# Row sums of squares of x tiles 1 and 2 taken from the transposed rows; two loads of the memory tokens issued after two weight pieces

## The chip, the cores and the metric

The kernel runs on all 8 cores of one Trainium2 chip, two dies of four cores. Each core computes the layer's output for its own 128 of the 1024 frames, and for that it works through keys and values of all 1024 frames itself; nothing is exchanged between cores. The metric is the device time in microseconds of the slowest core.

## The reference

One encoder layer with three groups of attention heads that share one input projection. What matters here:

```python
h = RMSNorm(x)                               # mean of x*x over 2048 features, per frame
a_q, a_k, a_v, a_gate, b_cq, b_ckv, b_kr, b_gate, m_q, m_gate = split(h @ w_in)
out_a = window attention (16 heads, 2 key heads, rotary) * silu(a_gate)
out_b = latent attention: keys and values are (rms_norm(b_ckv) @ b_w_kv_up), all 1024 frames * silu(b_gate)
out_m = attention over 256 memory tokens: (rms_norm(mem) @ m_w_kv) * silu(m_gate)
y = x + concat(out_a, out_b, out_m) @ w_o
```

The sum of squares of every frame (for the RMS norm of `x`) is what the change touches. All is float32; each product is made as three matmuls of operands that are split into a high part (`_hi`) and the rest (`_lo`).

## The kernel before

**Tiles.** `x` is cut into 8 tiles t of 128 frames, in an order of the core's own: tile 0 is its own frames, tile 1 its neighbour's. A tile comes transposed (features on partitions) in two halves of 128x1024, `x_raw`; three buffers hold them. ScalarE copies a half to `x_hi` (`x_high`), VectorE subtracts (`x_low`) and puts `x_lo` in the place of `x_raw`. TensorE multiplies both by the weights `kvr` for the latent and the rotary key (48 matmuls for a tile, 24 for a half), and two steps behind it the tile's latent is turned (`turn_latent`, L1477), multiplied up to keys and values (`up`), normed and turned (`turn_keys`, L1488).

**Weight pieces.** The rest of the weights comes as a stream of pieces n of 128x1024 (512 KB). A piece is loaded (`load_w`, L496), copied to `w_hi` (`high`, L694), subtracted to `w_lo` (`low`, L1058) and used by TensorE in 6 matmuls. The first 39 pieces are spread over tiles 2 to 7 by the tables `EARLY` (in the middle of a tile) and `LATE` (at its end): pieces 0 to 3 stand behind tile 2, pieces 4 to 6 in the middle of tile 3, 7 to 9 at its end, 10 to 12 in the middle of tile 4, and 35 to 38 behind tile 7. From piece 39 on (`XEND`) a second list sets the places; pieces 39 to 42 are followed by pieces for the memory tokens. Six raw buffers are used in turn at first, so that the load of piece n+6 waits until TensorE has used piece n (`w_used`).

**Sums of squares.** For tile 0 ScalarE squares the transposed halves (`own_square`) into the two buffers `xn`, and TensorE adds over the partitions by 8 matmuls for a half with a 128x2 tile of ones (`own_sums`, L1765). For tiles 1 to 7 the same rows are loaded once more in their natural layout (`load_natural`, L503: 512 KB a half, into the same two `xn` buffers, each load waiting until the square before in that buffer is done), and ScalarE squares and adds them in one instruction (`natural_square`, L718). Memory tokens have natural rows too. The sums land in `sx` and are counted by `xn_summed`.

**GpSimd's chain for a tile.** `token_mean(t)` (L612) waits for the tile's sums, then `latent_root(t)` makes the floor and the roots (L630 to L641) and `key_root(t)` (L595, on 128x4) the root for the key norm. VectorE waits for them in `key_sum(t)` (L1112) and `key_norm(t)` (L1117), and everything that stands behind on VectorE, weight pieces too, waits as well. Ahead of the chain for tile 2 GpSimd multiplies the 64 frames before the core's own, `prev_raw`, by a gain (L591); they are loaded by SP behind piece 9 (L553).

**SP's queue.** SP issues all large loads in one order written by hand; when one waits, all behind it wait. At tile 7 it issues the natural rows of tile 7, then the first two halves of the memory tokens (`load_memory(0, 0)` and `(0, 1)`, which wait until TensorE has used all `x` tiles), then pieces 41 to 44. ScalarE copies the memory halves to `mem_hi` ahead of pieces 42 and 43, by the list `T_MEM`.

Of the kernel before, what the change touches and what calls it, by code (L numbers as in the profile page):

```python
# [9 lines left out]
ALU = mybir.AluOpType  # L10
# [4 lines left out]
P = 128  # L15
# [84 lines left out]
EARLY = ((0, 0), (0, 0), (0, 0), (4, 7), (10, 13), (16, 20), (23, 27), (31, 35))  # L100
LATE = ((0, 0), (0, 0), (0, 4), (7, 10), (13, 16), (20, 23), (27, 31), (35, 39))
XEND = 39


UNITS = [("x", 0, 0), ("x", 0, 1), ("x", 1, 0), ("x", 1, 1), ("x", 2, 0), ("x", 2, 1), ("o", 0, 0), ("o", 0, 1)]
# [59 lines left out]
def layer(nc, io):  # L165
    with ExitStack() as ctx:
        def sem(name):
            return ctx.enter_context(nc.semaphore(name))
# [172 lines left out]
        own_squared, own_summed = sem("own_squared"), sem("own_summed")  # L341
# [75 lines left out]
        def hi_of(unit):  # L417
            kind, t, h = unit
            if kind == "x":
                return x_hi[:, (2 * t + h) % XHI]  # L420
            if kind == "o":
                return own_hi[:, 8 * h:8 * h + 8, :]
            return prev_hi if kind == "p" else mem_hi[:, t, 8 * h:8 * h + 8, :]

        def lo_of(unit):
            kind, t, h = unit
# [45 lines left out]
        def _(sp):  # L472
# [54 lines left out]
            for t in range(1, TT):  # L527
                if t == 1:
                    for n in range(RAW - 2):
                        load_w(n)  # L530
                if t + 1 < TT:
                    load_x(t + 1, 1)
                for n in range(*EARLY[t]):
                    load_w(n + RAW)
                load_natural(t, 0)
                if t + 2 < TT:
                    load_x(t + 2, 0)
                load_natural(t, 1)
                if t == 3:
                    sp.dma_start(near_sums[0:CHUNK, :], sx[CHUNK:, 2 * NEIGHBOUR:2 * NEIGHBOUR + 2]).then_inc(near_moved, 16)  # L540
                    sp.dma_start(near_sums[CHUNK:, :], sx[0:CHUNK, 2 * OWN:2 * OWN + 2]).then_inc(near_moved, 16)
                if t == TT - 1:
                    load_memory(0, 0)
                    load_memory(0, 1)
                if t == 1:
                    sp.wait_ge(x_used, 2)
                for n in range(RAW - 2, RAW) if t == 1 else range(*LATE[t]):
                    load_w(n if t == 1 else n + RAW)
                if t == 3:
                    sp.dma_start(rows[:, SOON_ROWS:], io["rows"][:, SOON_ROWS:].to_broadcast([P, rows.shape[-1] - SOON_ROWS])  # L550
                                 ).then_inc(rows_loaded, 16)
                if t == 2:
                    sp.dma_start(prev_raw[:], io["xpT"]).then_inc(prev_loaded, 16)  # L553
# [126 lines left out]
        def _(act):  # L680
# [33 lines left out]
            def natural_square(i, h):  # L714

                u = NAT[(i, h)]
                act.wait_ge(xn_loaded[u % XN], 16 * (u // XN))
                a.activation(xn[:, u % XN, :], xn[:, u % XN, :], ACT.Square, scale=D ** -0.5,  # L718
                             accum_out=sx[:, 2 * i + h:2 * i + h + 1]).then_inc(xn_summed, 1)

            def own_square(h):
                a.activation(xn[:, h, :].rearrange("p (k s) -> p k s", k=KT // 2), own_raw[:, 8 * h:8 * h + 8, :], ACT.Square,
                             scale=D ** -0.5).then_inc(own_squared, 1)

            def own_sums_out():
                act.wait_ge(own_summed, 2)
                a.activation(sx[:, 0:2], ps[:, 7, 0:4].rearrange("p (h c) -> p h c", c=2)[:, :, 0], ACT.Copy
                             ).then_inc(xn_summed, 2)

            def col(kind, t=0):  # L730
# [97 lines left out]
            own_square(0)  # L828
# [4 lines left out]
            own_square(1)  # L833
            kvr_high(2)
            kvr_high(3)
            for t in range(TT):
                if t >= 1:
                    for n in range(*EARLY[t]):
                        high(n)
                    if t == 5:  # L840
                        aq_out(0)
                        cq_high()
                    if t == 4:
                        cq_out()
                    if t == 2:
                        x_high(("o", 0, 0))
                        x_high(("o", 0, 1))
                    latent_high(t - 1)
                if t + 1 < TT and t != 2:
                    x_high(("x", t + 1, 0))  # L850
                if t >= 3:
                    natural_square(t - 1, 0)
                    natural_square(t - 1, 1)
                for n in range(*LATE[t]):
                    high(n)
                if t == 2:
                    x_high(("x", 3, 0))
                    natural_square(1, 0)
                    natural_square(1, 1)
                if t == 4:  # L860
                    act.wait_ge(angles_ready, 1)
                    for tile in (sin, cos):
                        a.activation(tile[:], tile[:], ACT.Sin).then_inc(trig_ready, 1)
                if t == 5:
                    ak_out()
                if t == 6:
                    ak_square()
                if t == 7:
                    aq_out(1)
                latent_out(t)  # L870
                if t == 0:
                    own_sums_out()
# [167 lines left out]
        def _(dve):  # L1040
# [7 lines left out]
            def low(n):  # L1048
# [290 lines left out]
            for t in range(TT):  # L1339
# [10 lines left out]
                        x_low(("o", 0, 1))  # L1350
                if t + 1 < TT and t != 2:
                    x_low(("x", t + 1, 0))
                if t == 6:
                    q_sum()
                if t == 7:
# [22 lines left out]
                                               ).then_inc(up_lo_ready, 1)  # L1378
                if t >= 1:
                    key_norm(t - 1)  # L1380
                if t == 3:
                    x_low(("p", 0, 0))
                if t == 4:
# [79 lines left out]
        def _(pe):  # L1463
# [16 lines left out]
            def turn_keys(t):  # L1480
                pe.wait_ge(k_normed, t + 1)
                wait(pe, kT_kept, t)
                if t == 0:
                    pe.wait_ge(xn_summed, 2)
# [277 lines left out]
            def own_sums(h):  # L1762
                pe.wait_ge(own_squared, h + 1)
                for k in range(KT // 2):
                    ins = mm(ps[:, 7, 2 * h:2 * h + 2], xn[:, h, k * P:(k + 1) * P], ones[:], start=(k == 0),  # L1765
                             stop=(k == KT // 2 - 1))
                ins.then_inc(own_summed, 1)

            pe.wait_ge(pool_consts, 3)
            for t in range(TT):  # L1770
                if t >= 3:
                    pe.wait_ge(c_kept, 2 * (t - 1))
                for k in range(KT):
                    if t == 0 and k % 8 == 0:
                        own_sums(k // 8)
# [149 lines left out]
```

## Time and profile before

| | us |
|---|---|
| median of 3 runs | 364.27 (363.72 to 364.97) |
| the profiled execution | 363.75 |
| its span on the slowest core, 3 | 361.8 |
| spans of the cores 0 to 7 | 359.6, 357.9, 356.7, 361.8, 356.3, 360.2, 357.0, 358.7 |
| busy on core 3: TensorE, its weight loads, VectorE, ScalarE, GpSimd | 332.7, 275.3, 265.4, 243.7, 77.7 |
| idle TensorE ahead of a piece that waits for `w_lo`, core 3 | 10.4 in 8 waits |

The span counts from the first to the last instruction of a core; 1.95 us of the profiled execution lie around it. TensorE is busy for 92% of the span, so time can be won where it waits, and lost wherever it is given more to do. A row of a timeline gives the start, the duration, the engine and line, what is written and read, and in brackets the idle time just before, with what ended it.

### The profile page before, as it was taken

The page shows a single profiled execution, that of the slowest core. Times are in us where ns is not written, and L with a number is a line of the kernel's source. Part 1 is how long each engine was busy: PE and PEld are TensorE (multiplying, and loading weights), DVE is VectorE, ACT ScalarE, POOL GpSimd, SP SyncE. Part 2 cuts the span into 40 slices and gives each one's busy share as a digit, 9 for nine tenths or more (in the row PEclk, how much of TensorE's full clock was granted, in tenths as well). Part 3 has the DMA queues.
Part 4 walks back from the last instruction along what each step waited for, and adds up shares of the span by engine and source line. Part 5 has one row for each costly group of instructions (what it writes and reads, how often), then busy time and mean ns, then how long its engine had stood idle before and what let it go on. Part 6 is the DMA issues. An engine that isn't in the chain of part 4 may idle for free.

```text
span 361.8 us, 5964 instructions; the slowest of 8 cores (356.3 to 361.8 us)
## 1 busy us (share of the span) xinstructions
PE 332.7 (92%) x1762; PEld 275.3 (76%) x1762; DVE 265.4 (73%) x374; ACT 243.7 (67%) x398; POOL 77.7 (21%) x92
## 2 busy tenths in 40 slices
PE   0999897969989999999699989999999989999995
PEld 0999786868889878887476648668888768878884
DVE  1754888886673387776699897496666679989992
ACT  3874967565682698657998486364575787868770
POOL 0046171817222114733236200010000000000000
PEclk9999999998999999999999999999999999999999
DMA  6999779998855878699998645155453999999961
GB/s 173 314 295 342 228 217 317 322 260 260 249 178 176 285 229 256 223 274 318 327 327 273 268 129 183 70 213 178 163 153 149 295 298 346 337 340 322 330 241 48
DMA packets 25103, 89.63 MB, mean 248 GB/s; under 512 B 3312, under 2 KB 3440, under 8 KB 24816
## 3 DMA queue, kind: packets, MB, share of 16 engines
q1 hardware_dynamic: 24928, 89.24, 76.0%
q8 instruction: 14, 0.23, 0.3%
q14 instruction: 17, 0.14, 0.1%
q10 hardware_dynamic: 144, 0.02, 0.0%
HBM read 88.20 MB, written 1.05 MB: 247 GB/s over the span
## 4 chain that ended last, share of the span: by engine, by line
PE 63%; DVE 10%; DMA 9%; ACT 7%; issue 6%; POOL 3%; ACTq 0%; DVEq 0%; SPq 0%; POOLq 0%
PE ps L1469 18%; PE ps L1471 17%; PE ps L1470 17%; DMA prev_raw<-in_xpT 3%; DMA x_raw<-in_xT 2%; ACT w_hi L694 2%; DMA w_raw<-in_w 2%; PE ps L1666 2%; DVE w_lo L1058 2%; PE ps L1641 2%; DVE w_lo L1054 2%; PE ps L1640 2%; DMA own_raw<-in_xoT 1%; PE ps L1765 1%; DVE spare_lo L1058 1%
## 5 line engine op out<-in xcount | busy, mean ns | idle before, releaser
L1058 DVE TENSOR_TENSOR w_lo<-w_raw,w_hi 128x1024 fp32r<-128x1024 f32 x70 | 83.3, 1221 | 16.3 <-ACT w_hi L694 15.3
L694 ACT ACTIVATE w_hi<-w_raw 128x1024 fp32r<-128x1024 f32 x70 | 71.2, 1053 | 18.8 <-DMA w_raw<-in_w 15.9
L1469 PE MATMUL ps<-w_hi,win_hi 128*128 128x512 f32 (+1 forms) x160 | 61.8, 386 | 12.9 <-DVE w_lo L1058 10.4
L1470 PE MATMUL ps<-w_hi,win_lo 128*128 128x512 f32 (+1 forms) x160 | 59.7, 373 | 0.0
L595 POOL TENSOR_TENSOR rr<-ss,mhalf 128x1 f32<-128x1 f32 (+5 forms) x35 | 37.0, 1057 | 84.5 <-DVE ss L1113 47.2
L1471 PE MATMUL ps<-w_lo,win_hi 128*128 128x512 f32 (+1 forms) x134 | 49.4, 369 | 0.0
L1469 PEld LDWEIGHTS ps<-w_hi,win_hi 128*128 128x128 f32 x160 | 30.5, 191 | 22.2 <-issue 17.7
L1469 PE MATMUL ps<-kvr_hi,x_hi 128*128 128x320 f32 x128 | 41.6, 325 | 1.0 <-DVE x_lo L1064 1.0
L1471 PE MATMUL ps<-kvr_lo,x_hi 128*128 128x320 f32 x128 | 40.2, 314 | 0.0
L1470 PE MATMUL ps<-kvr_hi,x_lo 128*128 128x320 f32 x112 | 34.6, 309 | 0.0
L1470 PEld LDWEIGHTS ps<-w_hi,win_lo 128*128 128x128 f32 x160 | 30.6, 191 | 4.5
L1064 DVE TENSOR_TENSOR x_lo<-x_raw,x_hi 128x1024 fp32r<-128x1024 f32 x14 | 17.7, 1264 | 16.1 <-ACT x_hi L707 15.8
L1471 PEld LDWEIGHTS ps<-w_lo,win_hi 128*128 128x128 f32 x134 | 25.7, 192 | 4.3
L1469 PE MATMUL ps<-w_hi,mem_hi 128*128 128x512 f32 x64 | 26.2, 409 | 0.1
L1469 PEld LDWEIGHTS ps<-kvr_hi,x_hi 128*128 128x128 f32 x128 | 24.8, 194 | 1.6 <-issue 1.2
L1469 PE MATMUL ps<-w_hi,mixT_hi 128*128 128x512 f32 x64 | 25.1, 392 | 0.5 <-DVE spare_lo L1058 0.5
L1470 PE MATMUL ps<-w_hi,mem_lo 128*128 128x512 f32 x64 | 25.1, 392 | 0.0
L1470 PE MATMUL ps<-w_hi,mixT_lo 128*128 128x512 f32 x64 | 24.9, 389 | 0.0
L1471 PEld LDWEIGHTS ps<-kvr_lo,x_hi 128*128 128x128 f32 x128 | 24.7, 193 | 0.0
L1058 DVE TENSOR_TENSOR spare_lo<-spare_raw,w_hi 128x1024 fp32r<-128x1024 f32 x16 | 19.3, 1221 | 5.2 <-ACT w_hi L694 5.0
L1470 PEld LDWEIGHTS ps<-kvr_hi,x_lo 128*128 128x128 f32 x112 | 21.1, 188 | 0.4
L1058 DVE TENSOR_TENSOR more_lo<-more_raw,w_hi 128x1024 fp32r<-128x1024 f32 x17 | 20.2, 1218 | 0.6 <-DVE st L1303 0.2
(272 smaller groups left out, 695.7 us busy)
## 6 DMA issues: line engine op xcount, KB each, us to landing
w_raw<-in_w SPq DMA_DIRECT2D x80, 512.0 KB, 6.4
spare_raw<-in_w SPq DMA_DIRECT2D x22, 512.0 KB, 7.6
more_raw<-in_w SPq DMA_DIRECT2D x17, 512.0 KB, 12.6
x_raw<-in_xT SPq DMA_DIRECT2D x14, 512.0 KB, 6.7
xn<-in_x_rows SPq DMA_DIRECT2D x14, 512.0 KB, 8.0
kvr_raw<-in_w_kvr SPq DMA_DIRECT2D x4, 640.0 KB, 11.1
mem_raw<-in_memT SPq DMA_DIRECT2D x4, 512.0 KB, 9.5
xn<-in_mem_rows SPq DMA_DIRECT2D x4, 512.0 KB, 6.4
```

Source lines behind the costliest of these rows:

```text
L595: return g.tensor_tensor(rr[s, a:b], ss[s, a:b], mhalf[s].to_broadcast([mhalf[s].shape[0], b - a]), ALU.pow)
L694: ins = a.activation(w_hi[:, n % SPLIT, :], piece_raw(n), ACT.Copy)
L1054: ins = v.scalar_tensor_tensor(out=piece_lo(n)[:, part], in0=piece_raw(n)[:, part], scalar=g_mem[:, 2 * i + j:2 * i + j + 1], in1=w_hi[:, ...
L1058: ins = v.tensor_tensor(piece_lo(n), piece_raw(n), w_hi[:, n % SPLIT, :].bitcast(F32), ALU.subtract)
L1064: v.tensor_tensor(lo_of(unit), raw_of(unit), hi_of(unit).bitcast(F32), ALU.subtract).then_inc(x_lo_ready, 1)
L1469: mm(out, a_hi, b_hi, start=start, stop=False)
L1470: mm(out, a_lo, b_hi, start=False, stop=False)
L1471: return mm(out, a_hi, b_lo, start=False, stop=stop)
L1640: mm(ps[:, 4 + half, :], qT[:, h, :], knT[:, h, keys], start=True, stop=False)
L1641: ins = mm(ps[:, 4 + half, :], qrT[0:BR, h, :], krT[0:BR, keys], start=False, stop=True)
L1666: ins = mm(ps[:, 3, h * BV:(h + 1) * BV], b_pT[:, k, :], vB[:, k, h * BV:(h + 1) * BV], start=(k == 0), stop=(k == TT - 1))
L1765: ins = mm(ps[:, 7, 2 * h:2 * h + 2], xn[:, h, k * P:(k + 1) * P], ones[:], start=(k == 0), stop=(k == KT // 2 - 1))
```

## The change

Tiles 1 and 2 (all below `OWNS = 3`) get their sums as tile 0 does, with one step more: ScalarE squares the transposed half, VectorE adds the two halves of the 1024 squares to 512 once (`own_halve`), and TensorE sums these by 4 matmuls with the ones. Their four natural loads and four natural squares go. Since `x_low` overwrites the raw half, it now waits for the square. `own_sums_out` brings each tile's sums from PSUM to `sx`. Apart from that, the loads of the memory's first two halves move on SP from ahead of pieces 41 to 44 to between 42 and 43.

```diff
+OWNS = 3
@@ SP
-                load_natural(t, 0)
+                if t >= OWNS:
+                    load_natural(t, 0)
...
-                if t == TT - 1:
-                    load_memory(0, 0)
-                    load_memory(0, 1)
...
                 for n in range(RAW - 2, RAW) if t == 1 else range(*LATE[t]):
+                    if t == TT - 1 and n == LATE[t][0] + 2:
+                        load_memory(0, 0)
+                        load_memory(0, 1)
@@ ScalarE
-            def own_square(h):
-                a.activation(xn[:, h, :].rearrange("p (k s) -> p k s", k=KT // 2), own_raw[:, 8 * h:8 * h + 8, :], ACT.Square,
+            def own_square(t, h):
+                wait(act, own_summed, 2 * t + h - 1)
+                a.activation(xn[:, h, :].rearrange("p (k s) -> p k s", k=KT // 2), raw_of(("x", t, h)), ACT.Square,
                              scale=D ** -0.5).then_inc(own_squared, 1)
...
                 if t + 1 < TT and t != 2:
                     x_high(("x", t + 1, 0))
-                if t >= 3:
+                if t + 1 < OWNS:
+                    own_square(t + 1, 0)
+                if t >= 4:
                     natural_square(t - 1, 0)
                     natural_square(t - 1, 1)
...
                 if t + 1 < TT:
                     x_high(("x", t + 1, 1))
+                if t + 1 < OWNS:
+                    own_square(t + 1, 1)
                 if t >= 1:
                     up_out(t - 1)
+                if 1 <= t < OWNS:
+                    own_sums_out(t)
@@ VectorE
+            def own_halve(t, h):
+                dve.wait_ge(own_squared, 2 * t + h + 1)
+                v.tensor_tensor(xn[:, h, 0:512], xn[:, h, 0:512], xn[:, h, 512:1024], ALU.add).then_inc(own_halved, 1)
+
             def x_low(unit):
                 dve.wait_ge(x_hi_ready, UNIT[unit] + 1)
+                if unit[0] == "x" and 1 <= unit[1] < OWNS:
+                    dve.wait_ge(own_squared, 2 * unit[1] + unit[2] + 1)
...
                 if t >= 1:
                     key_norm(t - 1)
+                if t + 1 < OWNS:
+                    own_halve(t + 1, 1)
@@ TensorE
+                parts = KT // 2 if t == 0 else KT // 4
+                for k in range(parts):
+                    ins = mm(own_sum(t)[:, 2 * h:2 * h + 2], xn[:, h, k * P:(k + 1) * P], ones[:], start=(k == 0),
+                             stop=(k == parts - 1))
...
+                    if k == 7 and t == 1:
+                        own_sums(1, 0)
...
                 if t >= 1:
                     up(t - 1)
+                if 2 <= t < OWNS:
+                    own_sums(t, 0)
+                if 1 <= t < OWNS:
+                    own_sums(t, 1)
                 for n in range(*LATE[t]):
                     piece(n)
```

VectorE from tile 1's halves on, before (`x_lo` is a half's low part, L1112 to L1117 the key norm of tile 0, L1081 the first step of the rotary angles):

```order
L1064 TENSOR_TENSOR x_lo<-x_raw,x_hi 128x1024 x2
L1376 SCALAR_TENSOR_TENSOR up_lo<-up_raw,cols,up_hi 128x1024 x2
L1103 TENSOR_TENSOR cT_lo<-ps,cT_hi 128x256
L1064 TENSOR_TENSOR x_lo<-x_raw,x_hi 128x1024 x2
L1112 TENSOR_REDUCE ss<-k_nat 128x4
L1113 TENSOR_SCALAR ss<-ss,floor_c 128x4
L1186 SCALAR_TENSOR_TENSOR kr_all<-kr_all,rr,rows 128x64
L1117 TENSOR_TENSOR k_nat<-ps,rr 128x512
L1081 CAST pos<-posi 128x9
```

The same place after the change (lines are those of the changed kernel):

```order
L1081 TENSOR_TENSOR x_lo<-x_raw,x_hi 128x1024
L1075 TENSOR_TENSOR xn<-xn 128x512
L1081 TENSOR_TENSOR x_lo<-x_raw,x_hi 128x1024
L1395 SCALAR_TENSOR_TENSOR up_lo<-up_raw,cols,up_hi 128x1024 x2
L1075 TENSOR_TENSOR xn<-xn 128x512
L1120 TENSOR_TENSOR cT_lo<-ps,cT_hi 128x256
...
L1129 TENSOR_REDUCE ss<-k_nat 128x4
L1130 TENSOR_SCALAR ss<-ss,floor_c 128x4
L1203 SCALAR_TENSOR_TENSOR kr_all<-kr_all,rr,rows 128x64
L1134 TENSOR_TENSOR k_nat<-ps,rr 128x512
L1075 TENSOR_TENSOR xn<-xn 128x512
```

Four additions of 128x512 (`xn<-xn`) stand between the low parts, the last of them behind the first key norm and ahead of the angles and of the first `w_lo`.

TensorE at the end of tile 2, before (the end of `up` of tile 1, then piece 0):

```order
L1469 MATMUL ps<-up_hi,cT_hi 128x512
L1470 MATMUL ps<-up_hi,cT_lo 128x512
L1471 MATMUL ps<-up_lo,cT_hi 128x512
L1469 MATMUL ps<-w_hi,win_hi 128x512
L1470 MATMUL ps<-w_hi,win_lo 128x512
L1471 MATMUL ps<-w_lo,win_hi 128x512
```

And after:

```order
L1490 MATMUL ps<-up_hi,cT_hi 128x512
L1491 MATMUL ps<-up_hi,cT_lo 128x512
L1492 MATMUL ps<-up_lo,cT_hi 128x512
L1793 MATMUL ps<-ones,xn 128x2 x8
L1490 MATMUL ps<-w_hi,win_hi 128x512
L1491 MATMUL ps<-w_hi,win_lo 128x512
L1492 MATMUL ps<-w_lo,win_hi 128x512
```

The eight small matmuls of both halves of tile 2 now stand directly ahead of piece 0; those of tile 1 stand in the middle of tile 1 and behind the first `up`.

SP around tile 7, before (`w_raw` are pieces, `xn` natural rows, `mem_raw` halves of the memory tokens):

```order
L496 DMA w_raw<-in_w 128x1024 x8
L503 DMA xn<-in_x_rows 128x1024 x2
L508 DMA mem_raw<-in_memT 128x1024 x2
L496 DMA w_raw<-in_w 128x1024 x4
L508 DMA mem_raw<-in_memT 128x1024
```

And after:

```order
L500 DMA w_raw<-in_w 128x1024 x8
L507 DMA xn<-in_x_rows 128x1024 x2
L500 DMA w_raw<-in_w 128x1024 x2
L512 DMA mem_raw<-in_memT 128x1024 x2
L500 DMA w_raw<-in_w 128x1024 x2
```

Pieces 41 and 42 go ahead of the two memory halves; pieces 43 and 44 stay behind them.

## Rows read from the trace of the kernel before

**Rows 1.** Spans and mean granted TensorE clock of the two slowest cores.

```profile
core 3: 361.8 us, clock 0.994
core 5: 360.2 us, clock 0.998
```

**Rows 2.** Waits of TensorE on core 3: us in total, times, longest.

```profile
PE ps L1469 <- DVE w_lo L1058: 10.4, 8, 2.9
```

**Rows 3.** Timeline of TensorE, core 3: start us, us, what, idle before.

```profile
17.33 1.84 PE L1765 MATMUL ps<-ones,xn 128*128 128x2 f32 x16
...
22.63 0.31 PE L1469 MATMUL ps<-kvr_hi,x_hi 128*128 128x320 f32 x1
...
27.51 0.39 PE L1469 MATMUL ps<-kvr_hi,x_hi 128*128 128x320 f32 x1 [0.98 <-DVE x_lo L1064]
...
40.51 0.63 PE L1488 MATMUL ps<-ident,k_nat 128*128 128x128 f32 x4 [0.99 <-DVE k_nat L1117]
...
46.40 0.47 PE L1469 MATMUL ps<-w_hi,win_hi 128*128 128x512 f32 x1 [0.30 <-ACT c_nat L738]
...
58.04 0.47 PE L1469 MATMUL ps<-w_hi,win_hi 128*128 128x512 f32 x1 [2.19 <-DVE w_lo L1058]
...
79.83 0.47 PE L1469 MATMUL ps<-w_hi,win_hi 128*128 128x512 f32 x1 [2.91 <-DVE w_lo L1058]
...
174.19 0.47 PE L1469 MATMUL ps<-w_hi,win_hi 128*128 128x512 f32 x1 [1.44 <-DVE w_lo L1058]
```

**Rows 4.** Timeline of VectorE, core 3, same columns.

```profile
21.03 1.23 DVE L1064 TENSOR_TENSOR x_lo<-x_raw,x_hi 128x1024 fp32r<-128x1024 f32 x1 [0.50 <-ACT x_hi L707]
25.54 1.82 DVE L1064 TENSOR_TENSOR x_lo<-x_raw,x_hi 128x1024 fp32r<-128x1024 f32 x1 [3.29 <-ACT x_hi L707]
...
56.68 3.48 DVE L1058 TENSOR_TENSOR w_lo<-w_raw,w_hi 128x1024 fp32r<-128x1024 f32 x3
...
72.37 0.69 DVE L1112 TENSOR_REDUCE ss<-k_nat 128x4 f32<-128x512 f32 x1 [0.83 <-POOL floor_c L641]
...
78.46 3.49 DVE L1058 TENSOR_TENSOR w_lo<-w_raw,w_hi 128x1024 fp32r<-128x1024 f32 x3
```

**Rows 5.** Timeline of GpSimd, core 3.

```profile
38.42 1.04 POOL L595 TENSOR_TENSOR rr<-ss,mhalf 128x4 f32<-128x4 f32 x1 [5.03 <-DVE ss L1113]
46.22 2.29 POOL L612 TENSOR_SCALAR ss<-sx 128x1 f32<-128x1 f32 x1 [6.76 <-ACT xn L718]
...
62.72 1.91 POOL L591 TENSOR_TENSOR prev_raw<-prev_raw,cols 128x1024 f32<-128x1024 f32 x1 [6.75 <-DMA prev_raw<-in_xpT]
...
72.03 0.24 POOL L641 TENSOR_SCALAR floor_c<-ss 128x1 f32<-128x1 f32 x1
```

**Rows 6.** Busy time by stretch, core 3; third number from the end: granted clock.

```profile
82.00:84.00 2.00, 2.00 (x7) 1.51 (x6) 1.71 (x3) 2.00 (x4) 1.01 (x2) 0.50 0.80 178
```

**Rows 7.** Timeline of TensorE, core 5, piece 10.

```profile
80.09 0.47 PE L1469 MATMUL ps<-w_hi,win_hi 128*128 128x512 f32 x1 [2.77 <-DVE w_lo L1058]
```

**Rows 8.** Timeline of ScalarE, core 3.

```profile
34.95 1.06 ACT L707 ACTIVATE x_hi<-x_raw 128x1024 fp32r<-128x1024 f32 x1 [2.04 <-DMA x_raw<-in_xT]
...
171.65 1.06 ACT L694 ACTIVATE w_hi<-w_raw 128x1024 fp32r<-128x1024 f32 x1 [1.80 <-DMA w_raw<-in_w]
...
174.77 1.04 ACT L707 ACTIVATE mem_hi<-mem_raw 128x1024 fp32r<-128x1024 f32 x1
```

**Rows 9.** Timeline of SP's queue, core 3: pieces 41 to 44 issued.

```profile
164.18 4.41 SPq L496 DMA_DIRECT2D w_raw<-in_w  x4
```

**Rows 10.** Loads issued at 52.6, 160.1, 164.2 and 142.9: KB, us to landing.

```profile
prev_raw<-in_xpT SPq DMA_DIRECT2D x1, 512.0 KB, 10.0
mem_raw<-in_memT SPq DMA_DIRECT2D x1, 512.0 KB, 8.2
w_raw<-in_w SPq DMA_DIRECT2D x1, 512.0 KB, 7.3
w_raw<-in_w SPq DMA_DIRECT2D x1, 512.0 KB, 4.9
```

More of the change, by code:

```diff
@@ L340, in layer @@
         own_loaded, prev_loaded, mem_loaded = sems("own_loaded", 2), sem("prev_loaded"), sems("mem_loaded", 4)
-        own_squared, own_summed = sem("own_squared"), sem("own_summed")
+        own_squared, own_halved, own_summed = sem("own_squared"), sem("own_halved"), sem("own_summed")
         xn_loaded, xn_summed, near_moved = sems("xn_loaded", XN), sem("xn_summed"), sem("near_moved")
@@ L423, in hi_of, with own_sum @@
             return prev_hi if kind == "p" else mem_hi[:, t, 8 * h:8 * h + 8, :]
+        def own_sum(t):
+            return ps[:, 7, 0:4] if t < 2 else ps[:, X_BANK(t + 1), 400:404]
         def lo_of(unit):
@@ L534, in _ @@
                     load_w(n + RAW)
-                load_natural(t, 0)
+                if t >= OWNS:
+                    load_natural(t, 0)
                 if t + 2 < TT:
                     load_x(t + 2, 0)
-                load_natural(t, 1)
+                if t >= OWNS:
+                    load_natural(t, 1)
                 if t == 3:
@@ L716, in natural_square, with own_sums_out @@
                 u = NAT[(i, h)]
-                act.wait_ge(xn_loaded[u % XN], 16 * (u // XN))
+                act.wait_ge(xn_loaded[u % XN], 16 * (u // XN - OWNS + 1))
                 a.activation(xn[:, u % XN, :], xn[:, u % XN, :], ACT.Square, scale=D ** -0.5,
                              accum_out=sx[:, 2 * i + h:2 * i + h + 1]).then_inc(xn_summed, 1)
-            def own_square(h):
-                a.activation(xn[:, h, :].rearrange("p (k s) -> p k s", k=KT // 2), own_raw[:, 8 * h:8 * h + 8, :], ACT.Square,
+            def own_square(t, h):
+                wait(act, own_summed, 2 * t + h - 1)
+                a.activation(xn[:, h, :].rearrange("p (k s) -> p k s", k=KT // 2), raw_of(("x", t, h)), ACT.Square,
                              scale=D ** -0.5).then_inc(own_squared, 1)
-            def own_sums_out():
-                act.wait_ge(own_summed, 2)
-                a.activation(sx[:, 0:2], ps[:, 7, 0:4].rearrange("p (h c) -> p h c", c=2)[:, :, 0], ACT.Copy
+            def own_sums_out(t):
+                act.wait_ge(own_summed, 2 * t + 2)
+                a.activation(sx[:, 2 * t:2 * t + 2], own_sum(t).rearrange("p (h c) -> p h c", c=2)[:, :, 0], ACT.Copy
                              ).then_inc(xn_summed, 2)
@@ L827, in _ @@
             x_high(("x", 0, 0))
-            own_square(0)
+            own_square(0, 0)
             act.wait_ge(cols_loaded, 16)
@@ L832, in _ @@
             x_high(("x", 0, 1))
-            own_square(1)
+            own_square(0, 1)
             kvr_high(2)
@@ L857, in _ @@
                     x_high(("x", 3, 0))
-                    natural_square(1, 0)
-                    natural_square(1, 1)
                 if t == 4:
@@ L871, in _ @@
                 if t == 0:
-                    own_sums_out()
+                    own_sums_out(0)
                 if t + 1 < TT:
                     x_high(("x", t + 1, 1))
+                if t + 1 < OWNS:
+                    own_square(t + 1, 1)
                 if t >= 1:
                     up_out(t - 1)
+                if 1 <= t < OWNS:
+                    own_sums_out(t)
                 if t == 0:
@@ L1352, in _ @@
                     x_low(("x", t + 1, 0))
+                if t + 1 < OWNS:
+                    own_halve(t + 1, 0)
                 if t == 6:
@@ L1380, in _ @@
                     key_norm(t - 1)
+                if t + 1 < OWNS:
+                    own_halve(t + 1, 1)
                 if t == 3:
@@ L1483, in turn_keys @@
                 if t == 0:
-                    pe.wait_ge(xn_summed, 2)
+                    pe.wait_ge(xn_summed, 4)
                 if t == 3:
@@ L1760, in turn_mixed, with own_sums @@
                 ins.then_inc(mix_turned, 1)
[L1762 to L1766, printed above, removed]
+            def own_sums(t, h):
+                if t == 0:
+                    pe.wait_ge(own_squared, h + 1)
+                else:
+                    pe.wait_ge(own_halved, 2 * t + h - 1)
+                    if h == 0:
+                        pe.wait_ge(xn_summed, 2 * t)
+                        pe.wait_ge(c_kept, 2 * t)
+                parts = KT // 2 if t == 0 else KT // 4
+                for k in range(parts):
+                    ins = mm(own_sum(t)[:, 2 * h:2 * h + 2], xn[:, h, k * P:(k + 1) * P], ones[:], start=(k == 0),
+                             stop=(k == parts - 1))
                 ins.then_inc(own_summed, 1)
@@ L1772, in _ @@
                     pe.wait_ge(c_kept, 2 * (t - 1))
+                if t == 3:
+                    pe.wait_ge(xn_summed, 6)
                 for k in range(KT):
                     if t == 0 and k % 8 == 0:
-                        own_sums(k // 8)
+                        own_sums(0, k // 8)
                     if k % 8 == 0:
```

## The prediction

> **What bounds the kernel now.** I read the spans first: core 3 is the slowest and core 5 follows 1.6 us behind [rows 1]. Then the waits: TensorE, busy nearly all the time, mostly waits for `w_lo` pieces, 10.4 us in 8 waits [rows 2]. The timeline shows where: 2.19 us ahead of piece 4 and 2.91 ahead of piece 10, and 1.44 ahead of piece 41 [rows 3]. Three shorter waits lie in tiles 1 and 2: 0.98 for a low half, 0.99 for the first key norm, 0.30 ahead of piece 0 [rows 3]. Everywhere else in this region TensorE is the bound, so work given to it is paid in full unless it falls into one of these waits. The waits for pieces 4 and 10 are not waits for data. VectorE takes `w_lo` 4 at 56.68 [rows 4] because it stands behind the key norm of tile 1, which waits for GpSimd's chain; this starts at 46.22, released by ScalarE's natural square after 6.76 us of idling [rows 5]. Piece 10, at 78.46, stands behind the key sum of tile 2, which waited 0.83 for GpSimd's floor [rows 4]; that chain could start only when `prev_raw` had come, 6.75 of idling, and ran from 62.72 to 72.27 [rows 5].
>
> **Added to TensorE.** For tile 0 a half's 8 small matmuls (16 records in the trace) take 1.84 us [rows 3]. With half as many, a half costs 0.92, the four halves 3.7. This is the largest price of the change; only the half in the middle of tile 1 stands at a wait. Here a rule of the Trainium skill speaks for a lower price: TensorE: Matmul & The Clock Gate, section Back-to-back issue gap, lets an isolated matmul with 1 to 64 moving columns follow after about 25 ns, which as an estimate would make the 32 records 0.8 us. The rows show 0.115 us for each, so the trace disagrees, since every record here brings weights of its own.
>
> **Tile 1, ScalarE and VectorE.** Four squares come and four go on ScalarE; a pass over 128x1024 takes it 1.06 [rows 8]. But the new ones stand between `x_hi` and `x_low`, which must wait for them. So `x_lo` of the first half, now 21.03 to 22.26 [rows 4], ends at 23.3, and TensorE, which began the tile at 22.63 [rows 3], begins 0.65 late. Its first half then ends at 27.2 (26.53 before, when its wait of 0.98 began), and the small matmuls run to 28.1. `x_lo` of the second half moves from 25.54 to about 26.6; it took 1.82 beside GpSimd's gain, 0.6 more than the first [rows 4], and will take 1.2 to 1.8. So TensorE resumes at about 28.2, 0.65 later than at 27.51. The small matmuls of the second half, 0.92, stand behind `up` with no wait to fill: 1.6 late.
>
> **Tile 2.** The last square stands directly behind the `x_hi` of 34.95 [rows 8] and pushes the first key norm back by 1.0: TensorE is released at 41.5 instead of 40.51 [rows 3], and the lateness falls to 1.0. Each addition of 128x512 on VectorE is half a low part of 1.23 [rows 4], 0.6 (bounds 0.3 and 1.23). The fourth, with the late key norm, moves VectorE's row back by 1.6, and `up` of tile 1 waits for it: 1.5 late. Two halves of small matmuls, 1.84, less the 0.30 that is no longer waited: piece 0 starts at about 49.4 instead of 46.40 [rows 3], 3.0 late. The first `w_lo` is 1.6 late only, and waits for no one.
>
> **Piece 4.** What the change gives back lies here. The sums of tile 1 are in `sx` at about 38, before GpSimd has ended the key root of tile 0 (38.42 to 39.46 [rows 5], now 1.0 later). The chain for tile 1 needs no natural square then and starts at about 40.5; with the 7.6 us that the chain of tile 2 takes from the end of the gain at 64.63 to 72.27 [rows 5], it ends at 48. VectorE begins the first four `w_lo` at about 46.6 (1.16 each, from the three in 3.48 [rows 4]), then two low halves of 1.23 and a copy of some 0.7, and is at the key sum at 54.4. Key sum 0.69 [rows 4], GpSimd's root 1.04 [rows 5], the norm and two small steps are some 2.9, so `w_lo` 4 is ready at 58.5. TensorE had been waiting from 55.85 on, comes 3.0 later now, at 58.85, and finds it ready. Against 58.04 this is **0.8 late**: the wait of 2.19 is gone, and more than its gain has gone into small matmuls. Bounds: 0.2 early if the small matmuls hide behind the two VectorE waits, 2.0 late if VectorE is no earlier than TensorE.
>
> **Piece 10.** `prev_raw` is issued behind piece 9, when TensorE has used piece 3, so 3.0 later: 55.6 instead of 52.6. It took 10.0 us to land [rows 10], with two natural rows of tile 2 and a half of `x` ahead of it besides pieces 6 to 9. Those natural rows are gone and the half came earlier; a load into an idle queue takes 4.9 [rows 10]. I take 6 (nearer to the short end, since four pieces spread over 4 us are all that is ahead): landing at 61.6 instead of 62.6. GpSimd's floor of tile 2 then comes at 71.3, before VectorE is free at 71.5, so the key sum gains the 0.83 that it waited [rows 4], and so does piece 10: 79.0 instead of 79.83. TensorE comes there at 77.7. **Gain 0.8** (bounds: a loss of 3.0 if the load takes 10 us again, a gain of 0.9 if it lands as into an idle queue, since VectorE is not free sooner).
>
> **The clock.** Right after the wait of 2.91 core 3 was granted half the clock, 0.50 from 82 to 84 [rows 6], so 1.2 instead of 2.4 GHz, for about 4.3 us, which cost 2.1. Core 5 waited 2.77 there [rows 7], at a mean clock of 0.998 [rows 1], and lost nothing. With a wait of about 1.3 core 3 may keep the clock; but which core loses it, and where, is decided from wait to wait, and I don't put it into the sum.
>
> **Pieces 41 and 42.** ScalarE waited 1.80 for piece 41, issued at 164.18 [rows 8, 9], which took 7.3 to land behind two memory halves. Without them it takes between 4.9 and 7.3 [rows 10]; at 4.9 it lands at 169.1, before ScalarE is free at 169.85. Then ScalarE's row moves 1.80 ahead, up to the first memory half, `mem_hi` at 174.77 [rows 8], which would be wanted at 173.0. That half is issued behind piece 42 now, at about 166.0 instead of 160.1 (four issues in 4.41 [rows 9]), took 8.2 [rows 10] and has only 7.0 left; at the 6.5 to 7.3 that I expect with two pieces ahead, ScalarE waits for it 0 to 0.3. `w_lo` 42 and the pieces behind follow ScalarE and VectorE here, not TensorE. **Gain 1.4** (0 to 1.8). The four natural loads as such (2 MB) give nothing more: SP's loads behind them are paced by buffers.
>
> **The sum.** On the profiled execution: 363.75, which is the span of 361.8 and 1.95 around it. Less 0.8 at piece 10 (in which the 0.8 late at piece 4 is swallowed by the wait that is left), less 1.4: 361.5. The median of the runs is 0.5 above that execution, so I forecast **362.0**, 0.6% faster.
>
> **The rivals.** (1) The slowest core also keeps its clock at piece 10: 2.1 less on core 3, but core 5 then sets the time, 360.2 less 0.8 and 1.3, so 358.1, which is 360.0 for the execution and 360.6 for the median. For it: a wait of 1.3 instead of 2.9. Against: the run's slowest core is the one with the worst luck, and other cores have waits to lose it at. (2) The memory halves take the place of piece 41: `mem_hi` comes as late as before because the half, issued 5.9 later, still needs 8.2 and lands at 174.2. Only 0.4 of the 1.4 is left, and if the gain at piece 10 falls to 0.4 as well, 363.5: no difference. It decides from a landing time of 7.0. (3) Slower: the small matmuls delay piece 3, hence piece 9's load, hence `prev_raw`, and the queue is no faster, so that it lands at 65.6, 3.0 late. GpSimd's chain, key sum and piece 10 follow with 3.0, TensorE waits 5 us there and very likely loses its clock once more. Less 1.4 at piece 41 this gives 365.9. It decides where the landing takes over 8.5 us, since beyond it the loss at piece 10 outweighs the 1.4. For it: 10.0 before [rows 10]; against: less stands in the queue.
>
> **How the numbers follow.** A measurement of this kernel can tell about 0.3% (1.1 us) from no change. I give the forecast 0.42, rival 1 0.18, rival 2 0.24, rival 3 0.16. Faster are the first two, 0.60; within 0.3% (363.2 to 365.4) rival 2, 0.24; slower rival 3, 0.16. The range goes from 359.6, 1.0 below rival 1 (a full 1.8 at piece 41 and 0.6 more from some other wait), to 365.4, leaving out most of rival 3.
>
> **What would show it.** In the profile after: piece 0 starts near 49.4 and piece 4 near 58.9 with no wait ahead; four groups of eight records of 0.92; `token_mean` of tile 1 near 40.5; `prev_raw` lands about 6 us after its issue and the wait ahead of piece 10 is 1 to 1.5; ScalarE takes piece 41 with no wait, and `mem_hi` starts near 173 plus the shift. I am wrong if TensorE still waits over 2 us for piece 4, if the wait for piece 10 is as long as before, or if ScalarE idles ahead of the first memory half.

## The result and the profile after

The changed kernel is slower: a ratio of 1.0125 to the kernel before, with an interval of 1.0082 to 1.0167, some 4.6 us. I had forecast 362.0, faster by 0.6%. In some executions one die runs at a lower clock and the time is some per cent longer; the ratios here leave these out, the medians (370.2 us against 364.27) do not. The profiled execution took 368.96, core 3 again the slowest.

Span and mean clock of the slowest core after, beside [rows 1]:

```profile
core 3: 366.9 us, clock 0.991
```

TensorE on core 3 after, at the places of [rows 3] and behind them (start us, us, what, idle before; lines are those of the changed kernel: 1490 to 1492 are the three matmuls of a product, 1793 the small ones, 1678 the turn of the first softmax):

```profile
28.31 0.39 PE L1490 MATMUL ps<-kvr_hi,x_hi 128*128 128x320 f32 x1 [0.54 <-DVE x_lo L1081]
...
47.90 1.84 PE L1793 MATMUL ps<-ones,xn 128*128 128x2 f32 x16
49.60 0.49 PE L1490 MATMUL ps<-w_hi,win_hi 128*128 128x512 f32 x1
...
58.91 0.39 PE L1490 MATMUL ps<-w_hi,win_hi 128*128 128x512 f32 x1
...
81.45 0.77 PE L1490 MATMUL ps<-w_hi,win_hi 128*128 128x512 f32 x1 [3.76 <-DVE w_lo L1069]
...
172.75 0.47 PE L1490 MATMUL ps<-w_hi,win_hi 128*128 128x512 f32 x1 [0.34 <-DVE w_lo L1069]
...
174.21 0.40 PE L1490 MATMUL ps<-w_hi,win_hi 128*128 128x512 f32 x1
...
178.15 0.47 PE L1490 MATMUL ps<-w_hi,win_hi 128*128 128x512 f32 x1 [1.52 <-DVE w_lo L1069]
...
214.31 1.94 PE L1678 MATMUL ps<-ident,b_p 128*128 128x128 f32 x8 [2.29 <-ACT b_p L928]
```

Read against the kernel before, these rows give the whole loss. Piece 4 is 0.9 late (58.91 against 58.04) without a wait. Piece 10 is 1.6 late, behind a longer wait (3.76, before 2.91), and so is piece 40 still (172.75, before 171.12). Piece 41 follows it without a wait and is level (174.21 against 174.19), and piece 42 is 0.3 early (178.15, before 178.42), so the second part of the change does win 1.6 to 1.9 there. But the softmax turn comes at 214.31, before at 210.67: 3.6 late, 3.9 lost in 36 us behind piece 42. From there to a wait of 1.06 that both traces have (297.86 after, 292.75 before) another 1.5 goes.

**The first loss** is that of `prev_raw`. GpSimd after, core 3 (L618 `token_mean`, L597 the gain of `prev_raw`, L647 the end of a tile's chain), against [rows 5]:

```profile
40.91 0.30 POOL L618 TENSOR_SCALAR ss<-sx 128x1 f32<-128x1 f32 x1
...
44.34 0.24 POOL L647 TENSOR_SCALAR floor_c<-ss 128x1 f32<-128x1 f32 x1
...
64.38 2.65 POOL L597 TENSOR_TENSOR prev_raw<-prev_raw,cols 128x1024 f32<-128x1024 f32 x1 [7.79 <-DMA prev_raw<-in_xpT]
...
73.66 0.24 POOL L647 TENSOR_SCALAR floor_c<-ss 128x1 f32<-128x1 f32 x1
```

VectorE there: `w_lo` 4, and the key sum of tile 2:

```profile
57.30 3.49 DVE L1069 TENSOR_TENSOR w_lo<-w_raw,w_hi 128x1024 fp32r<-128x1024 f32 x3
...
74.00 0.69 DVE L1129 TENSOR_REDUCE ss<-k_nat 128x4 f32<-128x512 f32 x1 [1.83 <-POOL floor_c L647]
```

And the load, issued at 55.80 (KB, us to landing):

```profile
w_raw<-in_w SPq DMA_DIRECT2D x1, 512.0 KB, 7.6
prev_raw<-in_xpT SPq DMA_DIRECT2D x1, 512.0 KB, 8.4
```

The chain of tile 1 is over at 44.6, `w_lo` 4 is done in time. But `prev_raw`, the fifth 512 KB load in 4.5 us, took 8.4 us and landed at 64.2 instead of 62.6, and GpSimd's chain, VectorE's key sum (which waits 1.83 where it waited 0.83) and piece 10 follow by 1.6.

**The second loss** begins in the load queue. Busy time by stretch on core 3, after (the last three numbers: granted clock, share of the load queue's time, GB/s):

```profile
160.00:170.00 10.00, 9.61 (x46) 7.83 (x44) 7.88 (x12) 7.20 (x15) 1.78 (x2) 1.00 0.72 237
...
175.00:195.00 20.00, 17.31 (x83) 13.35 (x82) 17.48 (x28) 14.65 (x20) 7.00 (x5) 1.00 1.01 315
```

And before:

```profile
160.00:170.00 10.00, 9.69 (x43) 7.64 (x43) 6.28 (x14) 7.76 (x16) 1.74 (x3) 1.00 1.00 297
...
175.00:195.00 20.00, 18.19 (x88) 14.34 (x87) 18.35 (x29) 18.45 (x27) 7.25 (x4) 1.00 0.94 312
```

SP's queue after says why (start, us, what is issued):

```profile
157.97 0.85 SPq L507 DMA_DIRECT2D xn<-in_x_rows  x2
165.61 1.69 SPq L500 DMA_DIRECT2D w_raw<-in_w  x2
167.38 0.85 SPq L512 DMA_DIRECT2D mem_raw<-in_memT  x2
```

For 6.8 us SP issues nothing, since the buffer of piece 41 is not free. Before, the memory halves filled this time [rows 10]. Over the eight cores the queue's share from 160 to 170 is 0.98 before and 0.80 after: 2 us of transfer are lost ahead of a stretch in which the queue is full in both kernels. Loads that were issued there then took 12 us (four pieces and two memory halves, 169.5 to 175.9) where they had taken 8.6 and 10.0 (166 to 176). ScalarE, which had no wait for piece 41 and none for the memory half, pays behind them (from 176 to 210 it waits 8.0 us for loads, before 3.4, of which 2.6 in one wait at 200.61):

```profile
171.38 1.04 ACT L700 ACTIVATE w_hi<-w_raw 128x1024 fp32r<-128x1024 f32 x1
...
174.47 1.04 ACT L713 ACTIVATE mem_hi<-mem_raw 128x1024 fp32r<-128x1024 f32 x1
...
183.42 1.34 ACT L697 ACTIVATE w_hi<-w_raw,cols 128x512 fp32r<-128x512 f32 x2 [1.84 <-DMA w_raw<-in_w]
```

The wait ahead of the softmax turn grows on all eight cores, from 1.05 to 1.09 before to 1.7 to 2.3 after. The Trainium skill (DMA: Bandwidth & Descriptors, section Where 436 GB/s comes from) gives some 358 GB/s as the limit of a core's transfers between HBM and SBUF; the stretches from 175 to 195 here, at 312 and 315, lie under it.

**The third loss** is the clock, again on core 3:

```profile
82.00:84.00 2.00, 2.00 (x6) 1.60 (x5) 2.00 (x4) 2.00 (x4) 0.00 (x0) 0.50 0.39 160
...
214.00:216.00 2.00, 1.69 (x8) 1.72 (x9) 1.79 (x3) 1.98 (x3) 0.00 (x0) 0.52 0.60 211
```

The loss behind piece 10 was there before [rows 6]; the one behind the softmax turn, after a wait of 2.29 (before 1.07), is new, and is the 1.5 at the end; the seven other cores, with waits of 1.7 to 2.3 there, kept their clock from 200 to 225. The clock by stretch on all cores shows a gain too, which I had not looked for: before, five of the eight cores ran at half clock for a while behind the wait of 2.2 ahead of piece 4 (mean 0.91 from 56 to 75); after, none does. But five do behind the longer wait for piece 10 (0.86 to 0.93 from 75 to 100), where before it was two.

### The profile page after: what moved, and what is told of

It is laid out like the page before. It is cut to its first block, busy times and chain, and to the rows that moved or that the text cites. A ratio compares the mean times of both kernels' runs of the same rounds, so it can differ in the third digit from the quotient of the medians.

```text
span 366.9 us, 6041 instructions; the slowest of 8 cores (358.4 to 366.9 us)
## 1 busy us (share of the span) xinstructions
PE 337.3 (92%) x1794; PEld 279.9 (76%) x1794; DVE 267.4 (73%) x378; ACT 244.2 (67%) x396; POOL 72.6 (20%) x92
## 3 DMA queue, kind: packets, MB, share of 16 engines
HBM read 86.10 MB, written 1.05 MB: 238 GB/s over the span
## 4 chain that ended last, share of the span: by engine, by line
PE 64%; DMA 12%; DVE 7%; ACT 7%; issue 6%; POOL 3%; ACTq 0%; DVEq 0%; SPq 0%; POOLq 0%
PE ps L1490 18%; PE ps L1492 17%; PE ps L1491 17%; DMA w_raw<-in_w 3%; DMA prev_raw<-in_xpT 2%; DMA xn<-in_x_rows 2%; DMA x_raw<-in_xT 2%; ACT w_hi L700 2%; PE ps L1687 2%; PE ps L1793 2%; PE ps L1661 2%; PE ps L1662 2%; DMA own_raw<-in_xoT 2%; DVE w_lo L1069 1%; PE ps L1678 1%
## 5 line engine op out<-in xcount | busy, mean ns | idle before, releaser
L1069 DVE TENSOR_TENSOR w_lo<-w_raw,w_hi 128x1024 fp32r<-128x1024 f32 x70 | 84.8, 1245 | 15.1 <-ACT w_hi L700 14.5
L1081 DVE TENSOR_TENSOR x_lo<-x_raw,x_hi 128x1024 fp32r<-128x1024 f32 x14 | 17.3, 1233 | 16.2 <-ACT xn L729 8.8
```

The costliest lines, as they stand in the source:

```text
L1069: ins = v.tensor_tensor(piece_lo(n), piece_raw(n), w_hi[:, n % SPLIT, :].bitcast(F32), ALU.subtract)
```

## The experiments

Theory A: two separate losses, `prev_raw`'s landing at piece 10 and the dry load queue ahead of piece 41. Rival B: one early delay, grown later. All ratios are to the kernel before on the same chip.

**The two parts apart.**

```diff
+                if t == TT - 1:          # memory halves where they were
+                    load_memory(0, 0)
+                    load_memory(0, 1)
```

> The change without its second part: the sums of tiles 1 and 2 as in the changed kernel, the two memory halves loaded where they were before. Theory A (two separate losses: prev_raw lands 1.6 us later and pushes piece 10 by as much; the later memory halves cost the rest): piece 10 on core 3 at about 81.4 as in the changed kernel, no new waits between 185 and 215, median about 364.3 + 1.6 = 365.9. Rival B (the late loss is only the early delay, grown at the places that it meets later): about 369 to 370, as the whole change.

> The kernel before with the second part alone: the two memory halves issued behind piece 42. Theory A: TensorE takes piece 42 or 43 some 1.9 us earlier, but the queue idles for about half of 165 to 170 and everything behind lands later; the softmax turn of 210.67 comes 2 us later than before, and some core loses its clock there: 366 to 368. Rival B: 362.5, the gain at piece 41 stays.

Measured: sums only 1.0052 (1.0024 to 1.0081), medians 365.8 to 363.2; memory only 1.0059 (1.0022 to 1.0095), 365.6. B falls: each part costs about half, and together they make 1.011, inside the interval of the whole. Sums only has the long waits at piece 10 (2.6 to 3.7 on the eight cores) and a softmax wait of 1.4 to 1.5; memory only has 0.8 to 2.2 at piece 10 (before 0.8 to 2.9; one core 4.7) and a softmax wait of 1.5 to 2.1 on seven cores. Core 0 shows what that can cost; memory only, the turn, then clock by stretch:

```profile
206.68 1.07 PE L1657 MATMUL ps<-ident,b_p 128*128 128x128 f32 x8 [1.94 <-ACT b_p L917]
```

```profile
206.00:212.00 6.00, 5.32 (x13) 2.13 (x14) 5.79 (x9) 5.89 (x9) 0.00 (x0) 0.66 0.32 108
212.00:218.00 6.00, 6.00 (x11) 2.81 (x10) 3.66 (x6) 0.00 (x0) 0.00 (x0) 0.50 0.00 0
```

From the turn to the wait of 1.05 near 290 this core takes 86.9 us, six others 82.0 to 82.1: 4.8 us lost after a wait that is 0.9 longer.

**`prev_raw` ahead of pieces 6 to 9**, in the changed kernel, and with the sums alone.

```diff
+                if t == 2:               # ahead of the pieces of tile 2
+                    sp.dma_start(prev_raw[:], io["xpT"]).then_inc(prev_loaded, 16)
                 for n in range(RAW - 2, RAW) if t == 1 else range(*LATE[t]):
...
-                if t == 2:
-                    sp.dma_start(prev_raw[:], io["xpT"]).then_inc(prev_loaded, 16)
```

> The changed kernel with prev_raw issued ahead of pieces 6 to 9 instead of behind them (at about 44.6, into a queue with two halves of x). Theory A (the landing of prev_raw sets GpSimd's chain, the key sum of tile 2 and with it piece 10): lands by 51, the key sum does not wait for GpSimd, piece 10 at about 79.6 instead of 81.45, wait ahead of it about 1.9 instead of 3.76, median about 368.3. Rival C (what sets piece 10 is VectorE's row, made longer by the additions, and TensorE's small matmuls): no change, 370.

> The sums of tiles 1 and 2 as in the changed kernel, memory halves as before, prev_raw issued ahead of pieces 6 to 9. Theory A: piece 10 at about 79.6, the rest as in the kernel before: 364.0, no faster than the kernel before by more than 0.3%, as the small matmuls take what the waits give back. Rival C: 366.

Measured: 1.0047 (1.0014 to 1.0081), where the whole change has 1.0125, a larger gain than Theory A had; and 0.9957 (0.9934 to 0.9980), faster than the kernel before, better than I expected. Sums with `prev_raw` first, core 3, TensorE, then the load and GpSimd:

```profile
60.11 0.47 PE L1490 MATMUL ps<-w_hi,win_hi 128*128 128x512 f32 x1 [0.60 <-DVE w_lo L1069]
...
79.77 0.47 PE L1490 MATMUL ps<-w_hi,win_hi 128*128 128x512 f32 x1 [0.78 <-DVE w_lo L1069]
```

```profile
prev_raw<-in_xpT SPq DMA_DIRECT2D x1, 512.0 KB, 5.5
```

```profile
56.98 1.91 POOL L597 TENSOR_TENSOR prev_raw<-prev_raw,cols 128x1024 f32<-128x1024 f32 x1
```

The wait ahead of piece 10 is 0.78 or 0.79 on every core, and no core loses its clock: it is 1.00 in every stretch that I read on all eight. Against the sums alone (1.0052) only the place of this load differs. So `prev_raw`'s late landing made the first loss, and C falls.

**The same move in the kernel before.**

> The kernel before with prev_raw issued ahead of pieces 6 to 9, natural rows and memory halves as they were. Theory A (prev_raw's landing alone made the waits at piece 10 long and unequal): the wait ahead of piece 10 falls to 0.8 or less on every core, the wait of 2.2 ahead of piece 4 stays, no core loses its clock there; ratio 0.995 to 0.997, so about as fast as the sums with prev_raw first (0.9957): the sums of tiles 1 and 2 are then worth nothing. Theory D (the sums have a gain of their own that was hidden behind prev_raw): ratio 0.999 to 1.000, and the sums are worth the 0.4%.

Measured: 1.0046 (1.0011 to 1.0081), slower, which neither theory said. The waits at piece 10 did fall to 0.78 on all cores, but those ahead of piece 4 rose from 2.2 to 3.2 and more on six. GpSimd, VectorE and TensorE, core 2, there:

```profile
55.89 1.90 POOL L591 TENSOR_TENSOR prev_raw<-prev_raw,cols 128x1024 f32<-128x1024 f32 x1
```

```profile
56.64 4.51 DVE L1058 TENSOR_TENSOR w_lo<-w_raw,w_hi 128x1024 fp32r<-128x1024 f32 x3
```

```profile
59.02 0.76 PE L1469 MATMUL ps<-w_hi,win_hi 128*128 128x512 f32 x1 [3.25 <-DVE w_lo L1058]
```

The three low parts take 4.51 instead of 3.48 [rows 4], where GpSimd's gain now runs beside the first of them: it had started 0.75 us earlier, and for 1.15 us the two rows overlap. The Trainium skill (SBUF — State Buffer, section SBUF: two separate sides) says that a VectorE operation with two inputs in SBUF and a GpSimd operation that reads SBUF lock each other out, the one that starts first holding the port for its whole instruction; the trace agrees, with 1.0 us added of the 1.15 that were left of the gain. The sums with `prev_raw` first have the same 4.51. Six of eight cores fell to half clock behind this wait. So a load that lands earlier can move a collision onto another place.

**What in the memory move costs.** All three on the kernel of 0.9957.

```diff
 e6: both halves behind piece 41
+                    if t == TT - 1 and n == LATE[t][0] + 1:
+                        load_memory(0, 0)
+                        load_memory(0, 1)
 e7: (0, 0) ahead of piece 41, (0, 1) behind piece 42
 e9: old order, but SP first waits for the buffer of piece 41
+                    wait(sp, w_used, BEHIND[RAW + LATE[t][0]] + 1)
                     load_memory(0, 0)
```

> Sums and prev_raw first as in the run of 0.9957, with both memory halves behind piece 41 instead of ahead of it. Theory Q (the loss comes from the load queue: SP waits for the buffer of piece 41 while the queue runs dry, and all loads behind land later): the queue is about half idle for some 5 us before piece 41's issue, as with two pieces, so most of the loss is there with one: ratio 1.002 to 1.004. Theory O (the loss comes from the order, each piece that goes ahead delays the memory): half of the loss, 1.000. Theory G (piece 41 was what was waited for, and the move gains): 0.992.

> Sums and prev_raw first, with the first memory half ahead of piece 41 as before and only the second behind piece 42. Theory Q: the first half keeps the queue busy for 1.6 us of the time that it would idle; the loss is half or less of that of two halves: ratio 0.997 to 1.000. Theory O: also half, 1.000, with the share of the queue as busy as before.

> Sums of tiles 1 and 2 and prev_raw first (the run of 0.9957), the two memory halves ahead of piece 41 as in the kernel before, but SP issues them only when the buffer for piece 41 is free: the order stays, only the queue runs dry before them. Theory Q (the loss of the later memory halves is the idle queue): mean share of the queue from 160 to 170 falls from 1.0 to about 0.8, the wait ahead of the softmax turn near 207 grows from 1.4 to about 2, ratio 1.002 to 1.006. Theory O (it is the order, pieces 41 and 42 ahead of the memory): 0.996 as without the wait.

Measured: e6 1.0144 (1.0093 to 1.0194), e7 1.0010 (0.9972 to 1.0048), e9 1.0054 (1.0012 to 1.0097). The last decides most: with the old order, holding SP until the buffer is free costs as much as the whole move did (1.0047 with `prev_raw` first). Its cores:

```profile
core 0: 357.7 us, clock 0.999
core 1: 363.4 us, clock 0.991
core 2: 356.7 us, clock 0.998
core 3: 361.7 us, clock 1.000
core 4: 362.8 us, clock 0.991
core 5: 357.5 us, clock 1.000
core 6: 364.3 us, clock 0.989
core 7: 358.6 us, clock 0.995
```

SP stands for 6.7 to 6.9 us on every core, and the queue's share from 158 to 168 falls on all of them (without the wait it is 0.97 to 1.02): to 0.70 to 0.76 on cores 1, 3, 4 and 6, and to 0.81 to 0.91 on the others. These four are 3 to 8 us slower than the rest, but 0.6 to 2.1 of that stood already at piece 10. They wait 2.3 to 5.3 us for piece 41 (the others 0.8 to 2.4; without the wait on SP at most 1.3 on any core); core 6:

```profile
176.24 0.77 PE L1491 MATMUL ps<-w_hi,win_hi 128*128 128x512 f32 x1 [5.34 <-DVE w_lo L1070]
```

Three of them also wait 2.1 to 2.8 ahead of the softmax turn (1.4 to 1.5 without). So G falls, and O as the only cause. What e9 shows is that a queue left dry there costs this much; part of its loss stands at piece 41, where the move itself gained, so that the move lost by this path alone is not shown. Not settled: e6 is slower than two pieces ahead, with a share of 0.87 from 160 to 170 (four times, 370.0 to 370.6; four cores lost clock behind softmax waits of 1.9 to 3.9); and e7, whose queue did not run dry (0.98), has 1.0010 and half clock on two cores, though its interval touches that of 0.9957. So the order may have a part of its own, whose size I can't give.

**Which engine sets pieces 4 and 10, and what the additions are for.**

```diff
-                parts = KT // 2 if t == 0 else KT // 4
+                parts = KT // 2          # and no own_halve on VectorE
```

> Sums of tiles 1 and 2 and prev_raw first, but without VectorE's four additions: TensorE sums each half with 8 small matmuls, so 3.7 us more on TensorE and 2.7 less on VectorE. If TensorE's row sets pieces 4 and 10, both come up to 2 us later: ratio about 1.001. If VectorE's row sets them (the waits of 0.58 and 0.79 there say so), the waits vanish and piece 10 comes at about the same time: 0.996 to 0.997.

Measured: no interval, but two times, 367.2 and 370.2, against 362.8 to 365.3 of the kernel before: slower than either expectation. The wait ahead of piece 4 fell under 0.5, that ahead of piece 10 stayed at 0.78 or 0.79 on all cores, though VectorE had less to do and TensorE more. VectorE idles there, 1.3 to 3.3 us on the eight cores, for ScalarE's high half of `x`, which comes behind copies of what TensorE has just made; core 3:

```profile
72.30 1.23 DVE L1081 TENSOR_TENSOR x_lo<-x_raw,x_hi 128x1024 fp32r<-128x1024 f32 x1 [2.89 <-ACT x_hi L713]
```

So with `prev_raw` out of the way piece 10 hangs on a chain that starts at TensorE, and neither engine's row sets it alone. What made the kernel slower is below, under the hardware.

**Tile 1 alone, and `prev_raw` out of the collision.** The sums of tile 2 cost TensorE 1.84, and I saw nothing that waits and that they free. So `OWNS = 2`; and then the gain where VectorE idles, ahead of the key root of tile 0:

```diff
-OWNS = 3
+OWNS = 2
...
+                if t == 1:               # SP, ahead of the natural rows and x(3, 0)
+                    sp.dma_start(prev_raw[:], io["xpT"]).then_inc(prev_loaded, 16)
...
+                if t == 1:               # GpSimd, between latent_root(0) and key_root(0)
+                    gain(("p", 0, 0))
                 key_root(t - 1)
```

> Sums from transposed rows for tile 1 alone, tile 2 by natural rows again, prev_raw first, memory as before. TensorE has 16 records (1.84 us) less in front of piece 0, VectorE two additions (1.3 us) less, of which one stood in its chain. Theory A: VectorE sets pieces 4 and 10, so they come 0.6 earlier than with both tiles: ratio 0.994. Rival: TensorE's small matmuls set them, 1.8 earlier: 0.991; or the natural rows of tile 2 delay prev_raw and the loads behind, and nothing is won: 0.996.

> Sums from transposed rows for tile 1 alone, memory as before, prev_raw loaded in tile 1 and gained by GpSimd ahead of the key root of tile 0, while VectorE waits for a half of x, instead of beside the first low part of piece 4. If GpSimd's gain beside VectorE is what lengthens the three low parts at 56 from 3.5 to 4.5, they take 3.5, piece 4 and piece 10 come 0.5 to 1 us earlier: ratio 0.992. If the gain now delays the key root of tile 0, or the load delays the halves of x: 0.996 or more.

> The kernel before (natural rows for tiles 1 and 2, memory as before) with prev_raw loaded in tile 1 and gained by GpSimd ahead of the key root of tile 0: the partner of the run of 0.9902, without the sums of tile 1. Theory A (the sums of tile 1 have a gain of their own, as GpSimd's chain for tile 1 need not wait for the natural squares): the wait of 2.2 ahead of piece 4 stays and costs some cores half the clock there, the wait of piece 10 is 0.8 or less: ratio 0.995 to 0.999. Rival: the place of prev_raw is all, and the sums of tile 1 only cost TensorE 1.8 us: 0.988 to 0.990.

Measured: e8 0.9940 (0.9909 to 0.9972), which can't be told from 0.9957, so what tile 2's sums are worth stays open; e11 **0.9902** (0.9869 to 0.9935, four times, 360.1 to 361.9); e12, with natural rows, 0.9994 (0.9955 to 1.0033). In e11, core 5, GpSimd, VectorE and TensorE:

```profile
35.38 2.97 POOL L597 TENSOR_TENSOR prev_raw<-prev_raw,cols 128x1024 f32<-128x1024 f32 x1 [2.06 <-DMA prev_raw<-in_xpT]
```

```profile
55.44 3.49 DVE L1069 TENSOR_TENSOR w_lo<-w_raw,w_hi 128x1024 fp32r<-128x1024 f32 x3
```

```profile
56.80 0.47 PE L1490 MATMUL ps<-w_hi,win_hi 128*128 128x512 f32 x1 [0.82 <-DVE w_lo L1069]
...
76.41 0.47 PE L1490 MATMUL ps<-w_hi,win_hi 128*128 128x512 f32 x1 [0.77 <-DVE w_lo L1069]
```

The low parts are back at 3.49, the waits at pieces 4 and 10 under 0.9 on all cores. In e12 the wait ahead of piece 4 is 1.65 to 2.24, and two cores lose clock there. Seven cores of e12 also wait 1.6 to 1.9 for the first key norm, and two lose clock behind it; in e11 that wait is 1.25 at most. So with the gain at this place the sums of tile 1 are worth 0.9%, and e11 is faster than the kernel before, and by its ratio than the changed one.

## Why the prediction was wrong

Of the 7.3 us between the span that the sum gave (359.6) and the measured one (366.9), 2.4 lie at piece 10, 3.6 between piece 41 and the softmax turn, and 1.5 in the clock behind it; the gain at piece 41 was 0.2 better than forecast.

- **Small matmuls, tile 1, tile 2, piece 4**: as worked out. Sixteen records in 1.84, so 0.92 for eight; the second half of tile 1 at 28.31 (28.2), piece 0 at 49.60 (49.4), piece 4 at 58.91 (58.85) without a wait, `token_mean` of tile 1 at 40.91 (40.5). The 25 ns of the Trainium skill (TensorE: Matmul & The Clock Gate, section Back-to-back issue gap) are for an isolated matmul; these records, which each bring weights, took 0.115 us, so they are no test of it.
- **Piece 10, the first step that failed**: "I take 6 (nearer to the short end)" for the landing of `prev_raw`. It took 8.4, and 1.6 late stands where 0.8 early was forecast. The issue (55.80 for 55.6) and the path behind it were right; the mis-sized term is the landing. Four pieces of 512 KB issued in the 4.5 us before took 3.5, 6.0, 6.0 and 7.6, which reads as each waiting for those ahead, and `prev_raw` was the fifth. The shorter queue that I counted on was there (in the trace before, with two natural rows and a half of `x` ahead, the four pieces took 8.0 to 9.2), but for `prev_raw` it was worth 1.6 us (8.4 for 10.0) and not 4. Rival 3 had this mechanism with a price of 3.0, the whole lateness of the issue with a landing of 10; it put the turning point at 8.5, and so by its own sum 8.4 would have been about even. That the kernel got slower is not its doing alone.
- **Pieces 41 and 42, the second**: the gain is there (piece 41 wins 1.6 of lateness, piece 42 1.9; I said 1.4), ScalarE waits neither for piece 41 nor for the memory half. What failed is that I ended the working there ("**Gain 1.4** (0 to 1.8)", with no bound on the side of a loss) and put what later loads lose at nothing without a reason. The move as a whole costs 0.6% by itself (1.0059), and on core 3 of the changed kernel 3.9 us go behind piece 42. The trace before showed the queue full from 155 to 190 (0.99 to 1.01 on core 3). Two loads that are held back while SP waits for a buffer leave a gap that every later load inherits; none of my rivals had that.
- **The clock**: I left it out of the sum as a matter of luck from wait to wait, and which core it hits stays that. But the runs show a sign: apart from e10, where cores fell to half clock they had just waited 1.8 to 5.3 us, mostly ahead of piece 4, piece 10, piece 41 or 42 and the softmax turn, while others with waits of 2.2 and more kept theirs; in e4, whose longest wait from piece 0 on is 1.75, no core lost it. Where the cost can be read on its own it is 1.5 (core 3 after) to 4.8 us (core 0, memory only).

## What to carry to other kernels

In this kernel, moving two loads later was not free, because the queue had nothing else to carry in the time that they left and was full behind it; look at the queue's share by stretch, and at what SP waits for, before at the piece that is waited for now. The landing time of `prev_raw` went by what was issued in the few us ahead of it (8.4 as the fifth of a burst, 5.5 ahead of it), so take such a time from a neighbour in the same burst and not from an idle queue. And when a chain of engines is shortened at one point, look for the next thing that joins it: here the sums paid only when `prev_raw` was moved out of the way.

## What the runs showed of the hardware

In e10 TensorE lost its clock without being idle in the profile. On core 1 it had 32 records of 128x2 matmuls in a row ahead of piece 0:

```profile
47.22 4.54 PE L1789 MATMUL ps<-ones,xn 128*128 128x2 f32 x32
```

```profile
48.00:50.00 2.00, 2.00 (x19) 2.00 (x18) 2.00 (x3) 0.71 (x2) 0.00 (x0) 0.93 0.11 43
50.00:52.00 2.00, 2.00 (x10) 2.00 (x10) 2.00 (x3) 0.14 (x2) 0.00 (x0) 0.50 0.00 0
52.00:54.00 2.00, 2.00 (x6) 1.52 (x6) 2.00 (x3) 1.00 (x2) 0.00 (x0) 0.50 0.00 0
```

TensorE is busy for the whole of each stretch, yet the granted clock falls to 0.50 (1.2 of 2.4 GHz) during the small matmuls and stays there up to about 56. Six of eight cores show such a loss between 48 and 58, and none in the changed kernel, where the row is half as long (1.84). VectorE's four additions, which I had counted as a cost, are what halves it.
